# Attention units of two heads from each of two key groups, and one unit for the first 16 tokens

**Trace summary.** One profiled execution on the slowest core, in us unless ns is written; L12 is line 12 of the kernel. 1 busy time (PEld: TensorE's weight loads), 2 busy tenths in 40 slices (PEclk: granted clock), 3 DMA queues, 4 the chain that ended last, 5 costly groups with the idle time before them and its releaser, 6 DMA issues.

```text
span 1746.3 us, 30221 instructions
## 1 busy us (share of the span) xinstructions
PE 1627.2 (93%) x12262; PEld 1496.5 (86%) x12262; DVE 1178.3 (67%) x2130; ACT 885.4 (51%) x1780; POOL 257.5 (15%) x254
## 2 busy tenths in 40 slices
PE   3998989999999789889998999999989999999987
PEld 3975989988899789669878989999988989989986
DVE  3774585367766877446666678775866678775864
ACT  3574464355555733345655334666455334565543
POOL 1112121022211021001121111112011111112011
PEclk9996989999999899869999999999999999999998
DMA  6420466534445332206317564443547554443541
GB/s 162 124 74 24 110 136 134 124 95 104 115 142 168 101 93 73 73 25 149 118 49 147 152 145 145 122 121 97 186 134 149 151 137 135 133 127 98 175 146 49
DMA packets 258084, 207.12 MB, mean 119 GB/s; under 512 B 76846, under 2 KB 250625, under 8 KB 257818
## 3 DMA queue, kind: packets, MB, share of 16 engines
q1 hardware_dynamic: 248998, 200.80, 41.6%
q10 hardware_dynamic: 8948, 4.40, 1.6%
HBM read 204.13 MB, written 1.05 MB: 117 GB/s over the span
## 4 chain that ended last, share of the span: by engine, by line
PE 65%; DVE 20%; ACT 7%; issue 3%; DMA 3%; POOL 1%; ACTq 0%; POOLq 0%; DVEq 0%
PE psum L885 62%; DVE weights_lo L1699 8%; PE psum L1018 3%; DMA weights<-in_b_w_in 2%; ACT weights_hi L1291 2%; ACT normed_hi L1384 1%; DVE normed_lo L1867 1%; DVE residual L1847 1%; DVE arena L1880 1%; ACT squares L1382 1%; DVE arena L1885 1%; DVE neg_max L2036 1%; POOL squares L2499 1%; DVE arena L1714 1%; DVE arena L1785 0%
## 5 line engine op out<-in xcount | busy, mean ns | idle before, releaser
L885 PE MATMUL psum<-normed_hi,weights_hi 128*128 128x256 f32 (+1 forms) x1872 | 562.1, 300 | 36.2 <-DVE weights_lo L1699 18.5
L885 PE MATMUL psum<-normed_lo,weights_hi 128*128 128x256 f32 (+1 forms) x1872 | 540.6, 289 | 0.0
L885 PE MATMUL psum<-normed_hi,weights_lo 128*128 128x256 f32 (+1 forms) x1872 | 539.8, 288 | 0.0
L1699 DVE TENSOR_TENSOR weights_lo<-weights,weights_hi 128x1024 fp32r<-128x1024 f32 (+1 forms) x374 | 461.0, 1274 | 79.8 <-ACT weights_hi L1291 79.6
L1291 ACT CAST weights_hi<-weights 128x1024 fp32r<-128x1024 f32 (+1 forms) x374 | 372.9, 1037 | 122.2 <-PE psum L885 74.0
L885 PEld LDWEIGHTS psum<-normed_hi,weights_hi 128*128 128x128 f32 x1872 | 361.0, 193 | 52.2 <-issue 39.8
L885 PEld LDWEIGHTS psum<-normed_lo,weights_hi 128*128 128x128 f32 x1872 | 361.5, 193 | 1.7
L885 PEld LDWEIGHTS psum<-normed_hi,weights_lo 128*128 128x128 f32 x1872 | 361.5, 193 | 0.0
L885 PE MATMUL psum<-arena 128*64 128x128 f32 (+17 forms) x2160 | 312.7, 316 | 13.9 <-issue 6.8
L885 PE MATMUL psum<-arena_rounded,weights_hi 128*128 128x256 f32 (+1 forms) x1536 | 294.2, 293 | 19.4 <-DVE arena_rounded L2015 10.1
L885 PEld LDWEIGHTS psum<-arena 64*128 64x128 f32 (+8 forms) x2160 | 224.7, 180 | 86.3 <-issue 58.3
(11 more groups left out here) (252 smaller groups left out, 1811.0 us busy)
## 6 DMA issues: line engine op xcount, KB each, us to landing
weights<-in_w_in SPq DMA_DIRECT2D x56, 1024.0 KB, 5.3
weights<-in_b_w_in SPq DMA_DIRECT2D x32, 1024.0 KB, 9.1
weights<-in_c_w_in SPq DMA_DIRECT2D x16, 1024.0 KB, 5.5
weights<-in_a_w_in SPq DMA_DIRECT2D x12, 1024.0 KB, 5.3
weights<-in_w_up SPq DMA_DIRECT2D x12, 1024.0 KB, 5.1
weights<-in_w_in SPq DMA_DIRECT2D x34, 256.0 KB, 4.6
weights<-in_a_w_in SPq DMA_DIRECT2D x32, 256.0 KB, 4.6
weights<-in_a_w_out SPq DMA_DIRECT2D x8, 1024.0 KB, 5.2
```

What stands on the lines that cost most here:

```text
L885: return do.matmul(out, lhsT, rhs, start=start, stop=stop, skip_group_check=True)
L1699: do.tensor_tensor(lo(p)[:, c, :], raw(p)[:, c, :], hi(p)[:, c, :].bitcast(F32), ALU.subtract) \
```

**Old kernel.**

| | before |
|---|---|
| time, median of 3 runs | 1750.79 us (1750.77 to 1751.56) |
| profiled execution: its own time | 1748.08 us |
| profiled execution: span of the profile | 1746.3 us |
| TensorE matmul busy | 1627.2 us, 93% of the span |
| VectorE busy | 1178.3 us, 67% |
| ScalarE busy | 885.4 us, 51% |
| GpSimd busy | 257.5 us, 15% |
| mean granted clock of TensorE | 0.956 |
| chain of waits, by engine | PE 65%, DVE 20%, ACT 7%, issue 3%, DMA 3%, POOL 1% |

**Reference program.**

```python
def sliding_window_attention(q, k, v, sinks, valid):      # 16 heads, 4 key groups, head size 64
    ...
    s = jnp.einsum('bnqhgd,bnkhd->bnhgqk', qb, kk) * (A_HD ** -0.5)
    ...
    s = jnp.where(mask[None, :, None, None], s, -jnp.inf)   # the last 128 keys
    m = jnp.maximum(s.max(axis=-1), sink)
    e = jnp.exp(s - m[..., None])
    p = e / (e.sum(axis=-1) + jnp.exp(sink - m))[..., None]
    o = jnp.einsum('bnhgqk,bnkhd->bnqhgd', p, vv)
...
def attention_branch(...):
    q, k, v, z = _split(u @ w_in, (A_W, A_KVW, A_KVW, A_W))
    ...
    return (o * jax.nn.silu(z.astype(jnp.float32))).astype(u.dtype) @ w_out
...
def nsa_attention(q, q_rot, kc, vc, ks, vs, kw, vw, gates, n_sel):   # 2 groups of 4 heads
    ...
        sc = jnp.einsum('bqghd,bngd->bghqn', qb, kc)        # 15 compressed keys
    ...
        ss = jnp.einsum('bqghd,bgqnjd->bghqnj', qrb, ksel)  # all keys so far
    ...
        sw = jnp.einsum('bqghd,bkgd->bghqk', qrb, kwb)      # all keys so far
    ...
        return gb[..., 0:1] * o_cmp + gb[..., 1:2] * o_slc + gb[..., 2:3] * o_win
```

**Patch.** A unit of A0, A1 and of the nsa part now takes two heads of each of two key groups, and its scores are issued in the order 0, 2, 1, 3, so that consecutive products take different halves of TensorE's rows; diff and dsa units had that order already. Value products are issued in pairs that write different halves of the result's rows, block by block, rather than one head after the other. The four 16-row units of A0 become one unit, in which the 16 first tokens of four heads are stacked to 64 rows in each of four maps; small copies gather those queries and sinks ahead of it. A0 has 9 units then. One more projection of `z` moves from the list of fillers to the groups ahead of the units in A0 and A1.

```diff
@@ plan_attention @@
-            for g in range(4):
-                for t, (q0, rows) in enumerate(TILES1):
...
-                        maps=[(q[part:part + 64, 4 * (g // 2) + x, q0:q0 + rows], k[part:part + 64, g // 2, k0:k0 + keys])
-                              for x in range(4)],
...
+            def unit(gp, xp, t):
...
+                    order=(0, 2, 1, 3), rows=rows, keys=keys, scale=A_SCALE, mask=C(f"win{t}")[0:rows, :], lam=None, gate=None,
+                    keep=None, packed=False,
+                    maps=[(q[half[s // 2], 4 * gp + 2 * xp + s % 2, q0:q0 + rows], k[half[s // 2], gp, k0:k0 + keys])
+                          for s in range(4)],
...
+                    values=lambda s, kb: v[0:TILES1[tiles[kb]][1], tiles[kb], 64 * (2 * gp + s // 2):64 * (2 * gp + s // 2) + 64],
...
+                    out=lambda s: (64 * (s % 2), 64, s // 2),
...
+                    by_ready=[(gated, lay.z[4 * gp + xp + 2].key)]))
+
+            def packed_unit():
...
+                    order=(0, 2, 1, 3), rows=4 * META, keys=META, scale=A_SCALE, mask=C("win0")[0:4 * META, :], lam=None, gate=None,
+                    keep=None, packed=True,
+                    maps=[(q_first[half[s // 2], 4 * META * (s % 2):4 * META * (s % 2) + 4 * META], k[half[s // 2], s % 2, 0:META]) for s in range(4)],
...
+            for gp in range(2):
+                for xp in range(2):
+                    unit(gp, xp, 1)
+                    if first == 0 and (gp, xp) == (1, 0):
+                        packed_unit()
+                        split_after((0, 0), (0, 1))
+                    unit(gp, xp, 2)
+                    if first or gp:
+                        split_after((gp, xp))
-            lay.lead = lay.k + lay.q[0:4] + lay.v + lay.q[4:8] + lay.z[0:1]
-            lay.steps = unit_steps(lay.units, lay.z[1:])
+            lay.lead = lay.k + lay.q[0:4] + lay.v + lay.q[4:8] + lay.z[0:2]
+            lay.steps = unit_steps(lay.units, lay.z[2:])
@@ plan_second @@
-                natural = dict(base, out=lambda s: (64 * (s % 2), 64, s // 2))
+                natural = dict(base, order=(0, 2, 1, 3), out=lambda s: (64 * (s % 2), 64, s // 2))
...
-                        return [(qs[part:part + 64, x, q0:q0 + P], ks[part:part + 64, 0:n]) for x in range(4)]
+                        return [(qs[half[s // 2], 2 * u + s % 2, q0:q0 + P], ks[half[s // 2], 0:n]) for s in range(4)]
@@ tensor_program, values @@
-                    for j in range(n):
-                        p0, pn, col = m["out"](j)
+                    if m.get("packed"):
+                        for j in range(n):
+                            _, pn, col = m["out"](j)
+                            probs = PT[0:META, j, 0, 0:4 * META].rearrange("p (x y t) -> p x y t", y=2, t=META)
+                            for y in range(2):
+                                ins = mm(bank[64 * y:64 * y + pn, col * 2 * META:(col + 1) * 2 * META], m["values"](j, 0), probs[:, :, y, :])
+                        ins.then_inc(*valued.mark(lay.name, i))
+                        return
+
+                    apart = (0, 2, 1, 3) if m["out"](0)[0] == m["out"](1)[0] else (0, 1, 2, 3)
+                    for pair in ((0,), (1,)) if n == 2 else (apart[0:2], apart[2:4]):
                         for kb, (_, kn) in enumerate(m["blocks"]):
-                            ins = mm(bank[p0:p0 + pn, col * P:col * P + m["rows"]], m["values"](j, kb),
-                                     PT[0:kn, j, kb, 0:m["rows"]], kb == 0, kb == nb - 1)
+                            for j in pair:
+                                p0, pn, col = m["out"](j)
+                                ins = mm(bank[p0:p0 + pn, col * P:col * P + m["rows"]], m["values"](j, kb),
+                                         PT[0:kn, j, kb, 0:m["rows"]], kb == 0, kb == nb - 1)
                     ins.then_inc(*valued.mark(lay.name, i))
@@ vector_program @@
+                    if at == 4 and name == "A0":
+                        dve.wait_ge(roped, lay.q[7].key)
+                        do.tensor_copy(lay.q_first.rearrange("p (c t) -> p c t", t=META), lay.q_all[:, :, 0:META]) \
+                            .then_inc(*dve_ready.mark(name, "first queries"))
...
```

More of the change, by code:

```diff
@@ L66, in shape_constants @@
     i, j = META + p, np.arange(META + P)[None, :]
-    parts["win0"] = add_mask(np.arange(META)[None, :] <= p)
+    parts["win0"] = add_mask(np.arange(META)[None, :] <= p % META)
+    parts["pack"] = (p // META == np.arange(4)[None, :]) * 1.0
     parts["win1"] = add_mask((j <= i) & (i - j < P))
@@ L242, in build @@
         neg_sinks = sbuf("neg_sinks", [P, 32])
+        pack_sinks = sbuf("pack_sinks", [P, 4])
+        neg_pack_sinks = sbuf("neg_pack_sinks", [P, 4])
         loglb = sbuf("loglb", [P, 16])
@@ L460, in plan_attention, with of_heads @@
-            lay.lead = lay.k + lay.q[0:4] + lay.v + lay.q[4:8] + lay.z[0:1]
-            lay.steps = unit_steps(lay.units, lay.z[1:])
+            q_first = carve(8 * META) if first == 0 else None
+            lay.q_first, lay.q_all = q_first, q
+            def unit(gp, xp, t):
+                q0, rows = TILES1[t]
+                tiles = [t - 1, t]
+                k0 = TILES1[tiles[0]][0]
+                keys = sum(TILES1[x][1] for x in tiles)
+                half = [slice(0, 64), slice(64, P)]
+                own = slice(4 * gp + xp, 4 * gp + xp + 3, 2)
+                def of_heads(x):
+                    return x[0:rows, 16 * j + 8 * gp:16 * j + 8 * gp + 8].rearrange("p (g x) -> p g x", g=2)[:, :, 2 * xp:2 * xp + 2]
+                lay.units.append(dict(
+                    order=(0, 2, 1, 3), rows=rows, keys=keys, scale=A_SCALE, mask=C(f"win{t}")[0:rows, :], lam=None, gate=None,
+                    keep=None, packed=False,
+                    maps=[(q[half[s // 2], 4 * gp + 2 * xp + s % 2, q0:q0 + rows], k[half[s // 2], gp, k0:k0 + keys])
+                          for s in range(4)],
+                    blocks=[(TILES1[x][0] - k0, TILES1[x][1]) for x in tiles],
+                    values=lambda s, kb: v[0:TILES1[tiles[kb]][1], tiles[kb], 64 * (2 * gp + s // 2):64 * (2 * gp + s // 2) + 64],
+                    sink=(of_heads(neg_sinks), of_heads(sinks)),
+                    out=lambda s: (64 * (s % 2), 64, s // 2),
+                    ready=[(roped, lay.k[gp].key), (roped, lay.q[4 * gp + 2 * xp + 1].key)],
+                    value_ready=[(copied_dve if x.on == "dve" else copied_act, x.key) for x in lay.v],
+                    how="gated", dst=o[:, own, q0:q0 + rows], by=z[:, own, q0:q0 + rows],
+                    by_ready=[(gated, lay.z[4 * gp + xp + 2].key)]))
@@ new lines, in packed_unit @@
+            def packed_unit():
+                half = [slice(0, 64), slice(64, P)]
+                lay.units.append(dict(
+                    order=(0, 2, 1, 3), rows=4 * META, keys=META, scale=A_SCALE, mask=C("win0")[0:4 * META, :], lam=None, gate=None,
+                    keep=None, packed=True,
+                    maps=[(q_first[half[s // 2], 4 * META * (s % 2):4 * META * (s % 2) + 4 * META], k[half[s // 2], s % 2, 0:META]) for s in range(4)],
+                    blocks=[(0, META)],
+                    values=lambda s, kb: v[0:META, 0, 64 * (2 * (s % 2) + s // 2):64 * (2 * (s % 2) + s // 2) + 64],
+                    sink=(neg_pack_sinks[0:4 * META, :], pack_sinks[0:4 * META, :]),
+                    out=lambda s: (0, 64, 2 * (s % 2) + s // 2),
+                    ready=[(roped, lay.k[1].key), (dve_ready, name, "first queries"), (dve_step, "pack sinks")],
+                    value_ready=[(copied_dve if x.on == "dve" else copied_act, x.key) for x in lay.v],
+                    how="gated", dst=o[:, :, 0:META], by=z[:, :, 0:META], by_ready=[(gated, lay.z[7].key)]))
@@ new lines, in split_after @@
+            def split_after(*pairs):
+                chunks = [c for gp, xp in pairs for c in (4 * gp + xp, 4 * gp + xp + 2)]
+                lay.units[-1]["split"] = (lay.o_src, [o[:, c, :] for c in range(DC)], chunks, 0.5, first)
+            for gp in range(2):
[7 more added lines that the diff above has]
+                        split_after((gp, xp))
@@ L753, in plan_second, with cmap, gate @@
                         if t else None))
-                for g in range(2):
-                    part = 64 * g
-                    def cmap(qs, ks, n, part=part, q0=q0):
-                        return [(qs[part:part + 64, x, q0:q0 + P], ks[part:part + 64, 0:n]) for x in range(4)]
-                    def gate(b, g=g, t=t):
-                        return cbg[:, t, :].rearrange("p (h b) -> p h b", b=3)[:, 4 * g:4 * g + 4, b]
-                    o = oc[:, 2 * g:2 * g + 2, q0:q0 + P]
+                for u in range(2):
+                    def cmap(qs, ks, n, u=u, q0=q0):
+                        return [(qs[half[s // 2], 2 * u + s % 2, q0:q0 + P], ks[half[s // 2], 0:n]) for s in range(4)]
+                    def gate(b, u=u, t=t):
```

(26 more changed lines are left out.)

**Predicted.** TensorE was taken to bound the kernel nearly everywhere, except the first attention layer's tail, bound by its units' own chain. The terms 13.8 + 1.8 + 7 + 8 - 6 gave 24.6 us saved, so 1726 us, between 1709 and 1741.

**Outcome.** The kernel now needs 3.0% less time.

The changed kernel takes 1697.79 us (median of 4 runs, 1696.89 to 1701.78) against 1750.78 us: a ratio of 0.9702, 95% interval 0.9685 to 0.9719, so 53 us less. The profiled execution took 1696.89 us, its span is 1695.0 us.

A forecast was written before the change was run, and what follows sets the result against it.

The forecast's parts named there:

- Scores that alternate between the halves of TensorE's rows: Sixteen units of 256-key scores, four in each attention and second layer, fall from 1.99 to 1.13 us: 13.8 us gained.
- Value products that alternate between the halves of the result's rows: Four full-block units gain 0.44 us each, 1.8 us; eight units mixing 16-key and 128-key blocks gain 0.9 each, 7 us.
- The first attention layer's tail: After its last projection, four 16-row units become one, eight tail steps six: 8 us gained beyond the products counted elsewhere.
- The charge of 6 us for moved projections and small copies: Both attention layers: two projections moved into the lead no longer cover waits; with new small copies, perhaps 6 us lost.
- The rival, a lower clock that starts earlier and spreads: Both attention tails become pure chain, low clock starts earlier, reaches output projection: near 1757 us; chance of slower 0.05.

**Why the prediction was wrong.**

It forecast 1726 us (1709 to 1741), faster, and the kernel took 1697.8: right in direction, but less than half of the gain. The forecast gain was 24.6 us, the measured one 53.0.

The main cause of the 53 us is that small products on TensorE got cheaper and that the tail of the first attention layer (its steps after the last projection) shrank from 43.2 to 21.2 us, and its time at the low clock from 34 to 7. With the row-half grouping and the value order both undone, and only the single first-token unit and the moved projection kept, the kernel took 1728.2 us: that part alone is worth 22.6 us. The other 30.4 us are the alternating products: 18.1 when only the row halves are undone (1715.9 us), 12.0 when only the value order is undone (1709.8 us). The split depends on the order: with the four first-token units put back into the changed kernel it took 1711.8 us, so there the single unit is worth 14.0 us. The 8.6 us between 14.0 and 22.6 belong to the parts together or to the moved projection, which no run takes alone.

Term by term:

- **Scores that alternate between the halves of TensorE's rows: 13.8 us forecast, 18.1 measured.** The mechanism was right; the sum counted the sixteen units of 256 keys (1.99 to 1.13 us) and left out 24 narrower ones, which gain 0.44 us at 15 keys (1.06 to 0.62), 0.45 at 128 (1.16 to 0.71) and 0.49 at 144 (1.25 to 0.76). The trace of before had 128 keys at 0.71 us in units that alternated already. In the second block, where TensorE hardly waits in the attention, the sum over all widths is 8 x 0.86 + 8 x 0.45 + 8 x 0.44 = 14.0 us, and undoing it cost 14.6. In the first block's two attention layers 10.8 on paper gave at most 6.6: the rest went into waits. That the term came out near its forecast is partly luck: the sum left out 11.0 us of narrow units, but counted the wide ones of the first block in full.
- **Value products that alternate between the halves of the result's rows: 1.8 us for full blocks and 7 for units that mix 16-key and 128-key blocks forecast, 12.0 measured.** The estimate of 0.9 us for a mixed unit came from the changes between 16 and 128 rows alone; the unit gained 1.41 (2.95 to 1.54). With half the changes, but both products of a pair in the same half of the result, it took 2.38 us: fewer changes give 0.57 us, and the other half, which the forecast counted only for full blocks, 0.84.
- **The first attention layer's tail: 8 us forecast for one first-token unit in place of four, 6 taken off for projections moved ahead and small copies; together 2 us, where 22.6 were measured, 17.0 of them in that layer.** This is the step that failed: it is 20.6 of the 28.4 us missing, and even by the 14.0 us of the single unit in the changed kernel, its own 8 us were 6 too low. The 8 us were not worked out from rows. The forecast saw the granted clock of 0.50 and used it for its slower rival, but not as the price of the old tail, though the trace of before had that price: 24 records of the same kinds took 4.87 us at 2.4 GHz and 8.71 at 1.2. Before, about 34 us ran at 1.2 GHz: TensorE was idle for 2.9 us, fell to the lower level and stayed there through small products and waits. With the single unit alone and the old products it was about 14 us, with the whole change 7. With the four first-token units put back into the changed kernel it was 27 us again. With 20 matmuls that nobody reads added in that kernel's waits, the clock stayed at 2.4 GHz throughout the tail, which took 30.7 us instead of 37.1. So at least 6.4 us of what the four units cost in the tail is clock, not work, in one profiled execution of each; the whole kernel gained 3.8 us by it (1708.0 for 1711.8).
- **The charge of 6 us for moved projections and small copies did not show.** In the second attention layer, with the moved projection as the only difference from before, the stretch took 115.8 us for 117.5. In the first layer no run separates it from the single unit.
- **The rival, a lower clock that starts earlier and spreads,** was wrong. With the shorter products and one projection less, but four first-token units, the first layer's tail had 27 us at 1.2 GHz for 34. In the second attention layer the stretch did grow, from about 3 to 7 us, and the layer still took 7.0 us less.

What stays open: how the rest of the single unit's gain splits between its fewer steps and the clock, since the added matmuls cost time themselves; and what the moved projection is worth in the first layer.

**What to carry to other kernels.**

Before summing what an order of small products saves, price every width in the trace that already has both orders: the gain here was nearly the same 0.45 us for 15 as for 144 columns, so the narrow products mattered nearly as much as the wide ones. Look for stretches at the lower clock and read them as a cost of their own: a chain of short units with waits in it can pay nearly twice for each product (8.71 us for 4.87), and fewer, fuller units, or work placed into the waits, give part of that back. Where TensorE was always busy, the savings by rows came true nearly one for one (14.6 us for 14.0); where units wait for one another, at most some six tenths did (6.6 for 10.8).

**What the runs showed of the hardware that was not expected.**

- Value products of 128 rows and 64 columns, all with the same rows, ran faster when neighbours wrote different halves of the result: sixteen records took 1.09 us, 1.14 with two products in a row in one half, 1.58 with four in a row.
- Between value products of 16 and of 128 rows the next product started 0.20 us after the last, whichever half it wrote; with the same rows and the same half it was 0.11 to 0.16 us.
- TensorE fell from 2.4 to 1.2 GHz after an idle time of only 1.79 us among 16-row products, and with the four units it stayed at 0.50 through a stretch in which it was busy for all of 5.00 us. The length of one idle time does not decide: with the single unit and the old products it fell while its records were busy for all of 5.00 us, after no more than 0.47 us of idle time, and in the changed kernel an idle time of 2.05 us, in the first attention layer before its tail, left it at 1.00:

```profile
104.46 1.04 PE L1053 MATMUL psum<-const,squares 128*16 128x128 f32 x8 [2.05 <-POOL squares L2563]
```

```profile
100.00:105.00 5.00, 2.95 (x26) 2.34 (x25) 4.83 (x11) 2.50 (x10) 1.15 (x1) 1.00 0.63 210
105.00:110.00 5.00, 4.92 (x40) 4.33 (x39) 4.83 (x11) 4.56 (x14) 1.90 (x1) 1.00 0.00 0
```
